# A Strassen level in the second half of a feed-forward layer, for the latent tokens, on eight cores

**Profiler page.** One profiled execution on the slowest core, in us unless ns is written; L12 is line 12 of the kernel. 1 busy time (PEld: TensorE's weight loads), 2 busy tenths in 40 slices (PEclk: granted clock), 3 DMA queues, 4 the chain that ended last, 5 costly groups with the idle time before them and its releaser, 6 DMA issues. The chain is left out here.

```text
span 1423.0 us, 17188 instructions; the slowest of 8 cores (1400.7 to 1423.0 us)
## 1 busy us (share of the span) xinstructions
PE 1304.7 (92%) x6550; PEld 1081.7 (76%) x6550; DVE 856.3 (60%) x1308; ACT 529.1 (37%) x819; POOL 30.2 (2%) x52
## 2 busy tenths in 40 slices
PE   3898999999999999989999999899889888896996
PEld 1376888888888888878788877785777767785885
DVE  1888788778778887861131146755543326646885
ACT  3473333333333323331111124444543234536764
POOL 0000000000000000000200000000021001000000
PEclk9999999999999999999999999999989989977998
DMA  8514566557555655569999889793220000327691
GB/s 268 184 59 133 170 186 191 165 164 222 165 177 177 193 164 164 189 164 301 297 279 253 245 242 283 225 279 122 71 78 1 1 15 1 119 89 266 230 350 56
DMA packets 93554, 246.85 MB, mean 173 GB/s; under 512 B 9888, under 2 KB 17952, under 8 KB 90528
## 3 DMA queue, kind: packets, MB, share of 16 engines
q1 hardware_dynamic: 93472, 245.74, 55.4%
HBM read 216.35 MB, written 29.36 MB: 173 GB/s over the span
## 5 line engine op out<-in xcount | busy, mean ns | idle before, releaser
L61 PE MATMUL bank<-b_hi,s_hi 128*128 128x512 f32 x620 | 246.4, 397 | 7.4 <-DVE s_lo L706 7.1
L62 PE MATMUL bank<-b_lo,s_hi 128*128 128x512 f32 x620 | 243.1, 392 | 0.0
L63 PE MATMUL bank<-b_hi,s_lo 128*128 128x512 f32 x620 | 242.6, 391 | 0.0
L61 PE MATMUL bank<-u_hi,w_hi 128*128 128x512 f32 (+1 forms) x528 | 194.3, 368 | 17.1 <-DMA u_lo<-u_l 13.8
L62 PE MATMUL bank<-u_lo,w_hi 128*128 128x512 f32 (+1 forms) x528 | 191.3, 362 | 0.0
L63 PE MATMUL bank<-u_hi,w_lo 128*128 128x512 f32 (+1 forms) x528 | 189.9, 360 | 0.0
L1138 DVE TENSOR_TENSOR w_lo<-w_raw,w_hi 128x512 fp32r<-128x512 f32 x88 | 60.7, 692 | 208.0 <-ACT w_hi L1132 207.8
L61 PEld LDWEIGHTS bank<-b_hi,s_hi 128*128 128x128 f32 x620 | 117.4, 189 | 34.1 <-DVE s_lo L706 8.0
L1132 ACT ACTIVATE w_hi<-w_raw 128x512 fp32r<-128x512 f32 x88 | 55.0, 629 | 218.9 <-DMA w_raw<-in_f_out 218.8
L63 PEld LDWEIGHTS bank<-b_hi,s_lo 128*128 128x128 f32 x620 | 117.2, 189 | 25.1
L62 PEld LDWEIGHTS bank<-b_lo,s_hi 128*128 128x128 f32 x620 | 117.6, 190 | 23.9 <-issue 1.3
(11 more groups left out here) (338 smaller groups left out, 2309.0 us busy)
## 6 DMA issues: line engine op xcount, KB each, us to landing
ada_w<-in_w_ada SPq DMA_DIRECT2D x80, 512.0 KB, 4.5
w_raw<-in_f_in SPq DMA_DIRECT2D x44, 512.0 KB, 6.8
w_raw<-in_f_out SPq DMA_DIRECT2D x88, 256.0 KB, 5.5
g_raw<-in_f_in SPq DMA_DIRECT2D x11, 2048.0 KB, 14.7
u_hi<-u_h SPq DMA_DIRECT2D x44, 384.0 KB, 4.4
u_lo<-u_l SPq DMA_DIRECT2D x44, 384.0 KB, 5.9
u_l<-v_r SPq DMA_DIRECT2D x55, 256.0 KB, 4.8
u_hi<-u_h SPq DMA_DIRECT2D x44, 256.0 KB, 4.1
```

Of the source, the lines that this page charges most:

```text
L61: pe.matmul(acc, w[0], x[0], start=start, stop=False)
L62: pe.matmul(acc, w[0], x[1], start=False, stop=False)
L63: return pe.matmul(acc, w[1], x[0], start=False, stop=stop)
```

**Old kernel.**

| quantity | value |
|---|---|
| time, median of 3 runs | 1425.99 us (1423.16 to 1440.81) |
| profiled execution, its time | 1424.8 us |
| span of the slowest core in it | 1423.0 us (cores 1400.7 to 1423.0) |
| TensorE matmuls busy | 1304.7 us (92%) |
| VectorE / ScalarE / GpSimd busy | 856.3 / 529.1 / 30.2 us |
| mean granted TensorE clock of the slowest core | 0.954 |
| DMA | 246.85 MB, mean 173 GB/s |

**Reference program.**

```python
def ffn_sublayer(x, g_pre, g_post, shift, scale, gate, w_in, w_out):
    h = modulate(rmsnorm(x, g_pre), shift, scale)
    a, b = jnp.split(h @ w_in, 2, axis=-1)
    y = (jax.nn.silu(a) * b) @ w_out                 # w_out: 2816 x 1024
    return x + MACARON_WEIGHT * gate[:, None, :] * rmsnorm(y, g_post)
```

**Patch.** The latent part of the second half becomes one Strassen level: seven products of half size (4 output blocks of 512 columns, 11 steps each), one after the other, 77 steps; the sums of the results are made by VectorE from PSUM. The context follows in one pass of 22 steps with 256 columns and all eight output blocks. The differences of u that the products need are made by VectorE in the first half (in place of the low parts), and u goes to DRAM unsplit for the latent tokens; both operands are then split after loading, in a ring of five. The sums of w_out come from GpSimd in 44 pieces during the first half, loaded from and stored to DRAM. The sums of squares of the first four norms move from VectorE to GpSimd, and the context becomes the last chunk to be normed in place of latent tokens 512 to 1,023.

```diff
+        w2s = put("w2s", [P, 2, 2, P], F32, at=kb(196))
+        u_op = nc.dram_tensor("u_op", [7, PAIRS, P, BANK], F32).ap()
+        uc_h, uc_l = (nc.dram_tensor(n, [FJ, P, CTX], F32).ap() for n in ("uc_h", "uc_l"))
+        w2_s = nc.dram_tensor("w2_s", [4, PAIRS, P, BANK], F32).ap()
...
+        Y_RING, YC_RING = 5, 4
+        Y_AT, YC_AT = (104, 112, 120, 128, 136), (124, 134, 104, 114)
...
-        def norm_accumulate(dve, q, n, k):
+        def norm_accumulate(pool, q, n, k):
 
             w = CHUNKS[q.steps[n][1]][1]
-            dve.wait_ge(q.squared, n * DK + k + 1)
+            pool.wait_ge(q.squared, n * DK + k + 1)
             if k >= 2:
-                dve.wait_ge(q.summed, n * (DK - 1) + k - 1)
+                pool.wait_ge(q.summed, n * (DK - 1) + k - 1)
             acc = norm_sq(q, n, 0)[:, 0:w]
-            dve.tensor_tensor(acc, acc, norm_sq(q, n, k)[:, 0:w], ALU.add).then_inc(q.summed, 1)
+            pool.tensor_tensor(acc, acc, norm_sq(q, n, k)[:, 0:w], ALU.add).then_inc(q.summed, 1)
...
-        n2 = Norms("n2", room1, [(kind, c) for c in (0, 2, 1) for kind in ("post", "pre")], 0, 1)
+        n2 = Norms("n2", room1, [(kind, c) for c in (0, 1, 2) for kind in ("post", "pre")], 0, 1)
...
+        def u_turn(dve, n, i):
+
+            done, turned = 5 * (n // 2), 4 * (n // 2)
+            dve.wait_ge(uo_s, done + (2, 3, 3, 4)[i])
+            if i:
+                dve.wait_ge(ut_s, turned + i)
+            out, a, b = ((u4_f[:, :], v_block(1), v_block(0)), (v_block(1), v_block(2), v_block(1)),
+                         (gt[:, :], v_block(2), u4_f[:, :]), (u3_f[:, :], v_block(3), gt[:, :]))[i]
+            dve.tensor_tensor(out, a, b, ALU.subtract).then_inc(ut_s, 1)
...
+            def row(i, src, of):
+                sp.dma_start(u_op[i, pair], src).then_inc(u_out[of], 16)
+
+            if b == 0:
+                sp.wait_ge(uo_s, done + 1)
+                row(0, v_block(0), 0)
+            elif b == 1:
+                sp.wait_ge(ut_s, turned + 1)
+                row(3, u4_f[:, :], 1)
+            elif b == 2:
+                sp.wait_ge(uo_s, done + 3)
+                row(2, v_block(2), 2)
+                sp.wait_ge(ut_s, turned + 2)
+                row(5, v_block(1), 1)
+                sp.wait_ge(ut_s, turned + 3)
+                row(4, gt[:, :], 2)
+            elif b == 3:
+                sp.wait_ge(uo_s, done + 4)
+                row(1, v_block(3), 3)
+                sp.wait_ge(ut_s, turned + 4)
+                row(6, u3_f[:, :], 3)
+            else:
+                for x, src, dst in ((uh_s, uc_room.bitcast(F32), uc_h), (ul_s, v_block(4, v_r).bitcast(F32), uc_l)):
+                    sp.wait_ge(x, pair + 1)
...
+        def w2s_load(sp, i):
+            if i >= len(PIECES):
+                return
+            p, x = PIECES[i]
+            if i:
+                sp.wait_ge(w2s_out, 16 * i)
+            for a in range(2):
+                sp.dma_start(w2s[:, a], f1_out[2 * p + a].rearrange("p (h m) -> p h m", h=2)[:, :, x * P:(x + 1) * P])\
+                    .then_inc(w2s_in, 16)
+
+        def w2s_store(sp, i):
+            if i >= len(PIECES):
+                return
+            p, x = PIECES[i]
+            sp.wait_ge(w2s_done, i + 1)
+            sp.dma_start(w2_s[:, p, :, x * P:(x + 1) * P].rearrange("k p m -> p k m"),
+                         w2s[:, :, :, :].rearrange("p a h m -> p (a h) m")).then_inc(w2s_out, 16)
+
+        def first_pool(pool):
+            a11, a21, a12, a22 = (w2s[:, a, h] for a in range(2) for h in range(2))
+            for i in range(len(PIECES)):
+                pool.wait_ge(w2s_in, 32 * (i + 1))
+                link(pool, "pool", pool.tensor_tensor(a22, a21, a22, ALU.add))
+                link(pool, "pool", pool.tensor_tensor(a21, a11, a21, ALU.subtract))
+                link(pool, "pool", pool.tensor_tensor(a11, a22, a11, ALU.subtract))
+                pool.tensor_tensor(a12, a12, a11, ALU.subtract).then_inc(w2s_done, 1)
 
         def first_scalar(act):
...
                 u3(n)
                 c22(n)
                 unit(3)
                 if n + 1 < H:
                     s_low(dve, n + 1, 2)
                 if not value:
-                    u_low(dve, n, 2)
+                    u_turn(dve, n, 1)
+                    u_turn(dve, n, 2)
+                if n == H - 1:
+                    y_low(dve, 0)
                 c21(n)
+                if not value:
+                    u_turn(dve, n, 3)
+            y_low(dve, 1)
             times_ctx(H - 1)
...
+            for i in range(2):
+                w2s_load(sp, i)
+                w2s_store(sp, i)
...
                     w1_load(sp, n + 2)
                 if gate:
                     u_store(sp, n, 0)
...
+            y_load(sp, 2)
             u_store(sp, H - 1, 3)
+            y_load(sp, 3)
             u_store(sp, H - 1, 4)
...
+            y_load(sp, 4)
...
+        Y_ORDER = (0, 1, 4, 5, 6, 3, 2)
+        W2_PART = {0: (0, 0), 1: (1, 0), 6: (1, 1)}
+        W2_SUM = {2: 2, 3: 3, 4: 0, 5: 1}
+        YL = 7 * PAIRS
+        NY = YL + FJ
...
+        def y_load(sp, s):
             if s == 0:
-                sp.wait_ge(s_lo_s, entry(H - 1, 0))
+                rows_out(sp, 0, H // 2 - 1)
+            if s < 2:
+                sp.wait_ge(p_mm, steps_before(H - 1) + STEP_OF[4 + s] + 1)
+            elif s == 2:
+                sp.wait_ge(p_mm, steps_before(H))
+            elif s == 3:
+                sp.wait_ge(u_s, adds_before(H))
+                rows_out(sp, 1, H // 2)
+            elif s == 4:
+                for b in range(5):
+                    rows_out(sp, b, H // 2)
+            elif s < YL:
+                y_read(sp, s - 5)
+            elif s < YL + YC_RING:
+                y_read(sp, (YL - 4, YL - 3, YL - 1, YL - 1)[s - YL])
+            else:
+                y_read(sp, s - YC_RING)
             if s >= 4:
-                sp.wait_ge(y_w_lo, s - 3)
-            sp.dma_start(w2_raw[:, s % 4], f1_out[j, :, mh * BANK:(mh + 1) * BANK]).then_inc(w2_in[s % 4], 16)
...
+            q, p = divmod(s, PAIRS)
+            i = Y_ORDER[q]
+            if i in W2_PART:
+                a, h = W2_PART[i]
+                src = f1_out[2 * p + a, :, h * BANK:(h + 1) * BANK]
             else:
-                y_read(sp, s - 4)
-            t0, w = (0, UW) if c == 0 else (UW, BANK)
-            for dst, src in ((u_hi, u_h), (u_lo, u_l)):
-                sp.dma_start(dst[s % 4][:, 0:w].bitcast(F32), src[j, :, t0:t0 + w]).then_inc(u_in[s % 4], 16)
+                if p == 0:
+                    sp.wait_ge(w2s_out, 16 * len(PIECES))
+                src = w2_s[W2_SUM[i], p]
+            sp.dma_start(yw_raw[s % Y_RING][:, :], src).then_inc(w2_in[s % 4], 16)
+            sp.dma_start(yu_raw[s % Y_RING][:, :], u_op[i, p]).then_inc(u_in[s % 4], 16)
...
+            act.activation(yw_hi[t][:, :], yw_raw[t][:, :], ACT.Copy).then_inc(s_hi_s, 1)
+            act.wait_ge(u_in[s % 4], 16 * u_loads(s))
+            act.activation(yu_hi[t][:, :], yu_raw[t][:, :], ACT.Copy).then_inc(b_hi_s, 1)
...
+            t = s % Y_RING
+            dve.tensor_tensor(yw_lo[t][:, :], yw_raw[t][:, :], yw_hi[t][:, :].bitcast(F32), ALU.subtract)\
+                .then_inc(s_lo_s, 1)
+            dve.wait_ge(b_hi_s, U_SPLITS + s + 1)
+            dve.tensor_tensor(yu_lo[t][:, :], yu_raw[t][:, :], yu_hi[t][:, :].bitcast(F32), ALU.subtract)\
+                .then_inc(b_lo_s, 1)
...
+        def y_latent(pe, s):
+            q, p = divmod(s, PAIRS)
+            t = s % Y_RING
+            pe.wait_ge(s_lo_s, W_SPLITS + s + 1)
+            pe.wait_ge(b_lo_s, U_SPLITS + s + 1)
+            for m in range(4):
+                if p == 0:
+                    y_claim(pe, q, m)
+                x = slice(m * P, (m + 1) * P)
+                last = split3(pe, bank[:, 4 * (q % 2) + m], (yw_hi[t][:, x], yw_lo[t][:, x]), (yu_hi[t][:, :], yu_lo[t][:, :]),
+                              p == 0, p == PAIRS - 1)
+                if p == PAIRS - 1:
+                    last.then_inc(y_full, 1)
+            if p < PAIRS - 1:
+                last.then_inc(p_mm, 1)
...
+        def y_context(pe, s):
+            j = s - YL
+            t = j % YC_RING
+            pe.wait_ge(s_lo_s, W_SPLITS + s + 1)
+            pe.wait_ge(u_in[s % 4], 16 * u_loads(s))
+            for m in range(DK):
+                b = 4 + m // 2
+                if j == 0 and m % 2 == 0:
+                    claim(pe, ("yc", b))
+                    pe.wait_ge(u_s, U_ADDS + 16 + m + 2)
+                    if m == 0:
+                        pe.wait_ge(n2.rooted, 2)
+                x = slice(m * P, (m + 1) * P)
+                last = split3(pe, bank[:, b, m % 2 * CTX:(m % 2 + 1) * CTX], (yc_hi[t][:, x], yc_lo[t][:, x]),
+                              (ycu_hi[t][:, :], ycu_lo[t][:, :]), j == 0 and m % 2 == 0,
+                              j == FJ - 1 and m % 2 == 1)
+                if j == FJ - 1 and m % 2:
```

(209 more changed lines are left out.)

239 lines of the change are left out of this document (82 added, 157 removed).

**After the run.** The edit cost 2.1% of the run time.

The changed kernel took 1453.47 us (median; 1450.27 to 1454.04), the kernel before 1424.58 us beside it: ratio 1.0213, 95% interval 1.0174 to 1.0252. It became slower by about 29 us, where 34 us of gain were forecast; whether the loss is over 2% stays open, since the interval includes 1.02. In some executions the cores of one die run at a lower granted clock and the time is longer; all ratios and intervals here leave these out, while the medians count every execution.

A forecast was written before the change was run, and what follows sets the result against it. The prediction took TensorE to bound the kernel where the change acts. From 1426 us it took 30 us for matmuls and 7 us for the norm, added 3 us of waits, and gave 1392 us, between 1377 and 1412.

The forecast's parts named there:

- VectorE's work in the first half is exchanged one for one, and GpSimd was nearly idle: First half: VectorE's added work replaces equal old work and GpSimd has room; no time was added to the forecast.
- the sum: Whole kernel: 1426 us, less 30 and 7 us, plus 3 us of new waits, giving 1392 us.
- The way to the other side: First half: 44 weight-sum pieces and stores block the queue, 21 passes grow 2 us each, about 1434 us; over-2% loss 0.07.
- 30 us less for 132 matmuls: Second half, latent products: 1,056 matmuls fall to 924, at 0.23 us each, all on the path, saving 30 us.
- 3 us of new waits in the context steps, for loads.: Context steps of the second half: 768 KB per 2.8 us is close to what the queues give, adding 3 us.
- Waiting for the latent operands stays about as large, 13.8 us.: Second half, start included: 2 MB bursts still stall loads of u, so the 13.8 us of waiting stays about as large.
- the ring of five: Second half: five buffers give about 11 us for some 6 us of load and 2 us of splitting; steady steps hold.
- 7 us less for the narrower norm of the last chunk.: After the second half: the last normed chunk is half as wide, so its 16.5 us of TensorE sums shrink about 7 us.
- The rivals: First half, experiments' other explanations: the chain and stores of u, GpSimd slowing VectorE, or added traffic; no chances given.

**Why the prediction was wrong.**

The main cause: the weight sums added in the first half put waits into the one DMA queue, and those delay the modulation loads behind them. (Modulation weights are 80 tiles of 512 KB that share one buffer; VectorE multiplies each once.) A load of the next piece of sums waits for the landing of the store of the piece before (61 us in all between 160 and 660 us on the slowest core), the modulation weights come late (VectorE waits 72 us for them there, where the kernel before had 21 us on that core), and in that stretch TensorE stands idle for 28 us and loses 12 us more to a lower granted clock (0.98 on average instead of 1.00). The first half ends 37 to 53 us later on the eight cores. With the same loads, sums and stores in another order in the queue the kernel took 1415.7 us instead of 1453.5, 0.9953 (0.9934 to 0.9971) of the time before the change.

- **"VectorE's work in the first half is exchanged one for one, and GpSimd was nearly idle", so nothing was put in the sum for the first half.** This is the step that failed: it cost 44 us on the average of the cores. The amounts of work were right: VectorE's busy time for 2,445 matmuls went from 367 to 380 us. But an engine's load was not what could go wrong. VectorE had a wait of 32 us for modulation loads on the slowest core before the change, because their buffer is single: the next load goes out only when the last one has been used. A load like that has little slack, and a wait in front of it in the queue comes out at VectorE when it outlasts the use of the buffer; VectorE's other work stands behind it.
- **The way to the other side was named**: that the small pieces block the queue, each of 21 passes grows by 2 us, and the kernel takes about 1434 us. The mechanism came, at 47.0 / 21 = 2.2 us a pass on the slowest core. But it was left out of the sum, its 1434 us lies outside the stated range (1377 to 1412), and a loss of over 2% was given a chance of 7%. The kernel came out at 1453 and not 1434 us because less was gained behind the first half than the 34 us of the sum: from there to the end it is 16 us less on the average of the cores. The delay could have been weighed from the change itself: a wait for a landing, 2.9 us on average here, once in every pass right behind the store that it waits for.
- **30 us less for 132 matmuls**: the count was right, 924 in place of 1,056. The second half as a whole fell by 8 to 31 us on the eight cores, 22 us on average, near the 27 us that matmuls and context gave together in the sum. That agreement is partly luck, by the next point.
- **3 us of new waits in the context steps, for loads.** Mis-sized, and the cause was another. The 528 matmuls of 256 columns need 528 x 0.117 = 62 us; the steps took 87 us. Moving ScalarE's part of a norm one step later shortened them to 75 us, so about half of the 25 us is the exchange of waits between ScalarE and VectorE, two engines that work in the order of their programs and depended on each other once in each of eight steps. On top of the other order in the queue this edit took the kernel to 0.9877 (0.984 to 0.9915). What holds the steps at 75 us was not tried; ScalarE still waits 15 us for loads of the weights there, and sums on GpSimd still lengthen VectorE's instructions. The second half fell nearly as forecast all the same because the kernel before took some 35 us there above the pace of its matmuls (339.4 us against 1,056 x 0.23 + 528 x 0.117 = 305 us on core 7), with the same exchange in it (ScalarE waited 23 us for VectorE's scaled values from 820 to 972 us). After the change it is 40 us, 25 in the context steps and 15 in the latent ones: the new waits took the place of old ones, which the sum did not have.
- **Waiting for the latent operands stays about as large, 13.8 us.** Right: TensorE waited 13.8 us for them on core 7 and 12.0 us on core 0, the start included, so the ring of five held.
- **7 us less for the narrower norm of the last chunk.** Not seen: the matmuls of these sums are busy for 10.9 us instead of 16.4 us, but the stretch from the end of the second half to the mixer's next projections went from 62.7 to 64.0 us. TensorE has new waits there, 4.9 us for the weights that multiply the core's own tokens. Their loads used to start 16 us before the end of the second half and now start 11 us after it.

The rivals fell. Without any weight sums, but with the new differences and stores of u, the first half ended at 625 to 630 us on the eight cores, about as before the change (624 to 629), and the kernel took 1409.2 us (0.9887, 0.9856 to 0.9918); so the new chain of u costs nothing there that shows. With GpSimd's sums cut to 4 of 128 columns and all transfers kept, the kernel took 1446.0 us, and VectorE's instructions were back at their old length; so it is not mainly GpSimd's arithmetic. The new order kept every byte of the added traffic, so it is not mainly that either. Between the new order and no sums at all there stay about 7 us for the sums themselves. A second buffer for the modulation weights, the other cure that the account suggests, was not tried.

The Trainium skill, page "DMA: Bandwidth & Descriptors", section "Anatomy of one DMA — SWDGE (gpsimd) path", says that DMA engines do not wait on semaphores and that such a wait happens on the sequencer that issues the transfer, before it is dispatched. The section is on transfers that GpSimd issues; the trace agrees for the queue of SyncE here: the queue's instruction stream stood for 4.1 us at one such wait (418.2 to 422.3 us), and transfers that had nothing to do with it came after.

**What to carry to other kernels.**

Before adding transfers to a queue that works in order, look for the load in it with the least slack (single buffer, a consumer that already waits), and count what waits may now stand in front of it; a load that waits for the landing of the store just issued was a costly neighbour here. Put such a pair apart in the order: longer waits in the queue (135 us instead of 81) cost 37 us less, because less that was urgent stood behind them. And where two engines exchange values in every step, let the one use what the other made a step earlier; here that took 12 us off the stretch and off the end.

**What the hardware showed that was not expected.**

GpSimd and VectorE lengthen each other's instructions. VectorE in the context steps of the kernel after, from 973 us:

```profile
973.51 1.78 DVE L512 SCALAR_TENSOR_TENSOR res<-res,gain_post,r_rstd 128x512 f32<-128x512 f32 x1
975.22 0.68 DVE L531 TENSOR_TENSOR res<-res,xin 128x512 f32<-128x512 f32 x1
```

and GpSimd at that time:

```profile
973.20 1.54 POOL L439 TENSOR_TENSOR r_rstd<-r_rstd,r_sq 128x512 f32<-128x512 f32 x1 [1.90 <-ACT r_sq L480]
```

The scaling that overlaps GpSimd's sum takes 1.78 us, where it takes 0.75 us alone (at 960.89 us). GpSimd's sums of 128 columns in the first half take 0.46 us at the least, with medians from 0.46 to 0.79 us by line, and 1.32 us in single cases beside VectorE (at 401.32 us). The Trainium skill, page "SBUF — State Buffer", section "Who interferes with whom", says that a VectorE instruction with two inputs in SBUF contends with a GpSimd instruction that reads SBUF, and that one blocks the other. The trace agrees: the lengthening of 1.03 us is about the 1.23 us for which the two overlap. In the first half it cost little here, some 7 us and not clear of noise by the run with GpSimd's sums cut; what the norm sums on GpSimd cost in the context steps was not measured by itself.
